# Moving the first tile's routing ahead of, and the last tile's output product behind, the seam between two phases

**Profile.** The page is one execution under the profiler, slowest core; times in us unless marked ns, Lnnn a source line. Parts: engine busy times, 40 slices in busy tenths (PEclk is TensorE's granted clock), DMA queues, the critical chain, the costliest instruction groups (busy, mean ns, idle before and its releaser), DMA issues.

```text
span 3890.2 us, 41786 instructions
## 1 busy us (share of the span) xinstructions
PE 3337.0 (86%) x11673; PEld 1828.2 (47%) x11673; DVE 2324.4 (60%) x4936; ACT 1387.1 (36%) x3803; POOL 1432.0 (37%) x1246
## 2 busy tenths in 40 slices
PE   5898999799995988897797798889779779878876
PEld 1798667455554543443353253344335325434432
DVE  4472421256654877578567657756856765775685
ACT  2240011134431444433433443443343344434333
POOL 0120311000000445544544554544454554454444
PEclk8999999899998999999999999999899999999998
DMA  8233631422325999999999999999999999999997
GB/s 315 82 102 141 222 128 45 163 93 86 97 75 205 414 425 427 414 427 419 411 427 420 420 410 426 427 406 427 417 405 427 420 425 408 421 426 415 426 427 330
DMA packets 211904, 1264.38 MB, mean 325 GB/s; under 512 B 26362, under 2 KB 51586, under 8 KB 75332
## 3 DMA queue, kind: packets, MB, share of 16 engines
q0 software_dynamic: 159824, 1114.89, 68.7%
q1 hardware_dynamic: 51844, 146.99, 10.8%
HBM read 1213.44 MB, written 48.35 MB: 324 GB/s over the span
## 4 chain that ended last, share of the span: by engine, by line
PE 25%; DMA 24%; DVE 7%; issue 6%; POOL 4%; ACT 3%; POOLq 0%; DVEq 0%; SPq 0%; ACTq 0%
DMA e_buf<-in_experts,e_idx 24%; PE ps L1893 20%; PE ps L1585 4%; POOL e_buf L1840 4%; DVE e_buf L1960 2%; ACT e_diag L1934 1%; DVE r_pos L1633 1%; DVE r_work L1638 1%; ACT e_wts L1932 1%; DVE r_iu L1633 1%; DVE r_row L1668 0%; DVE r_work L1667 0%; PE ps L1910 0%; DVE r_top L1629 0%; ACT e_acts L1931 0%
## 5 line engine op out<-in xcount | busy, mean ns | idle before, releaser
L1893 PE MATMUL ps<-e_buf,e_diag 128*128 128x512 f32 x4096 | 1955.0, 625 | 403.2 <-ACT e_diag L1934 333.7
L1840 POOL DMA_INDIRECT e_buf<-in_experts,e_idx x1024 | 1285.7, 1256 | 1263.3 <-PE ps L1893 1013.9
L1960 DVE SCALAR_TENSOR_TENSOR e_buf<-e_buf,e_h 128x1024 f32<-128x1024 f32 x1024 | 1240.5, 1225 | 799.0 <-DMA e_buf<-in_experts,e_idx 781.0
L1893 PEld LDWEIGHTS ps<-e_buf,e_diag 128*128 128x128 f32 x4096 | 774.4, 198 | 1507.9 <-issue 764.6
L1931 ACT ACTIVATE e_acts<-e_dots 128x1 f32<-128x1 f32 x1024 | 207.2, 202 | 1435.6 <-DVE e_buf L1960 1433.7
L1934 ACT ACTIVATE e_diag<-ident,e_wts 128x128 f32<-128x128 f32 x1024 | 411.0, 401 | 34.5
L1932 ACT ACTIVATE e_wts<-e_acts,e_gate 128x1 f32<-128x1 f32 x1024 | 301.5, 294 | 34.1 <-ACT e_acts L1931 1.0
L1585 PEld LDWEIGHTS ps<-r_h2T,r_wq 128*128 128x128 f32 x2304 | 269.7, 193 | 34.0 <-issue 34.0
L1585 PE MATMUL ps<-r_h2T,r_wq 128*128 128x128 f32 x2304 | 270.4, 276 | 3.0 <-DMA r_wq<-in_w_query 3.0
L1149 PE MATMUL ps<-xo_w_out,xo_catT 128*128 128x512 f32 (+1 forms) x576 | 254.7, 596 | 9.0 <-DMA xo_w_out<-in_w_out 7.5
L75 PE MATMUL ps<-p_wth,hT_high 128*128 128x512 f32 (+1 forms) x432 | 173.1, 401 | 10.9 <-PEq L461 10.9
(11 more groups left out here) (328 smaller groups left out, 2792.2 us busy)
## 6 DMA issues: line engine op xcount, KB each, us to landing
m_w<-in_w_mod SPq DMA_DIRECT2D x12, 2048.0 KB, 9.3
e_buf<-in_experts,e_idx POOLq DMA_INDIRECT x1024, 13.1
p_wt<-in_w_rows SPq DMA_DIRECT2D x6, 2048.0 KB
proj_d<-p_ev POOLq DMA_DIRECT2D x48, 256.0 KB, 2.3
x_zgv<-proj_d SPq DMA_DIRECT2D x8, 1536.0 KB, 6.3
p_w<-in_w_chan SPq DMA_DIRECT2D x20, 512.0 KB, 4.4
r_wq<-in_w_query SPq DMA_DIRECT2D x4, 2048.0 KB
xbc_d<-p_res POOLq DMA_DIRECT2D x12, 516.0 KB, 4.8
```

Of the source, the lines that this page charges most:

```text
L1840: return pool.indirect_dma_start(out=buf[s][:], out_offset=None, in_=io["experts"], in_offset=bass.IndirectOffsetOnAxis(ap=numbers, axis=0 ...
L1893: last = nc.tensor.matmul(g.bank(cols), diag[:, k % RING, :], buf[k % RING][:, D + cols * 512:D + (cols + 1) * 512], start=(k == 0), stop= ...
L1960: V.scalar_tensor_tensor(out=down, in0=down, scalar=1.0, in1=row, op0=ALU.mult, op1=ALU.mult, accum_out=out).then_inc(sem, 1)
```

**Starting point.**

| what | value |
|---|---|
| median of three runs | 3894.29 us (3891.82 to 3894.47) |
| the profiled execution | 3891.64 us, span 3890.2 us |
| busy: PE, DVE, ACT, POOL | 86%, 60%, 36%, 37% of the span |
| DMA, whole span | 325 GB/s mean |
| gathers (queue q0) | 1114.89 MB, 68.7% of 16 engines' span |
| one query block (`r_wq<-in_w_query`) | 2048 KB, four of them |
| one expert slot: gather issue, dot, products | 1256 ns, 1225 ns, 4 x 625 ns |
| longest parts of the chain that ended last | gathers' DMA 24%, expert sums on PE 20% |

**Task.**

```python
x = x + g1 * y                                   # y: mixer, ends in concat([y, o]) @ w_out
h = rmsnorm(x, norm_ffn[l]) * (1 + sc2) + sh2    # second norm
x = x + g2 * peer(h, ...)

def block_fn(xb):                                # peer, 128 rows at a time
    qd = (xb @ w_query).reshape(-1, 8, 2, 128)
    s1, s2 = qd[:, :, 0] . sub_keys1, qd[:, :, 1] . sub_keys2
    v1, i1 = top_k(s1, 16); v2, i2 = top_k(s2, 16)
    top_s, pos = top_k(v1 + v2 (all 256 pairs), 16)
    idx = (i1 * 128 + i2)[pos]; g = softmax(top_s)
    act = gelu(expert_down[idx] . xb)
    return sum_k (g * act)_k * expert_up[idx_k]
```

**Modification.** Arrays that the mixer and the experts use in turn are allocated once (`Kept`) and shared by name: the eight gather buffers are the memory of `w_out`; query block 0 lies on `dec`, `xdt` and `xend`, block 2 on `cat` and `catT`, block 3 on `x`, `x1`, `h2` and `junk`; only block 1 has memory of its own. Query block 0, the keys and tile 0's rows are loaded during the mixer's last tile; tile 0's transposes and the product of block 0 take the place of the last output product at the mixer's end. In the experts, TensorE forms block 1 and the scores of blocks 0 and 1, then the last tile's output product, two of its sixteen weight chunks at a time, each of which frees a gather buffer. Its residual stands behind the first half of tile 0's search, its norm and modulation on both sides of the first dots. Blocks 2 and 3 are loaded after x1 and h2 of the last tile have been stored, and tile 0's second half and tile 1's router get piece tables of their own.

```diff
+class Kept:                     # allocates; w_out, rows, wide, xs, chan, h2T
+        self.buf = [flat(self.w_out[:, 2 * s:2 * s + 2, :]) for s in range(RING)]
+        self.wq0, self.wq2, self.wq3 = query(wide[:]), query(flat(rows[:, 0:4, :])), query(flat(rows[:, 4:8, :]))
...
 # mix_prompt, sync
+            sp.wait_ge(y_ps, NT)
+            sp.wait_ge(su_ps, NT)
+            sp.dma_start(kept.wq0, io["w_query"][0]).then_inc(pre_wq, 16)
+            sp.wait_ge(gprod, NT)
+            sp.dma_start(kept.keys, io["sub_keys"]).then_inc(pre_keys, 16)
+            sp.wait_ge(y_used, NT)
+            sp.wait_ge(out.h2_stored, 32)
+            sp.dma_start(kept.router_h2, g.h2_d[0:P, :]).then_inc(pre_h2, 16)
             load_x(NT - 1)
...
 # mix_prompt, tensor
-            out.product(pe, NT, range(0, 2 * KD), False, P)
+            pe.wait_ge(pre_h2, 16)
+            pe.wait_ge(gs_ready, NT + 1)
+            turn_h2(g, kept.router_h2).then_inc(pre_T, 1)
+            pe.wait_ge(pre_wq, 16)
...
+            for m in range(4):
+                query_product(g, kept.wq0, kept.h2T, 0, m)
 # mix_prompt, scalar
-            for n in (NT - 1, NT):
-                out.norm2(act, n, P)
+            act.wait_ge(pre_T, 1)
+            keep_h2T(g, kept.h2T).then_inc(pre_kept, 1)
+            out.norm2(act, NT - 1, P)
 # mix_prompt, vector
             out.modulate(dve, NT - 1, False, P)
-            out.residual(dve, NT, False, P)
-            out.modulate(dve, NT, False, P)
...
 # Router
+    def tensor_first(self, pe):
...
+        for b in (1, 2, 3):
+            pe.wait_ge(self.wq_in[b], 16)
+            for m in range(4):
+                last = query_product(g, self.wq[b], self.h2T, b, m)
+                if m == 3:
+                    last.then_inc(self.q_ps, 1)
+                if m % 2:
+                    yield
+                if m == 1 and b != 2:
+                    self.tensor_scores(pe, 0, b - 1)
+                    yield
+            if b != 2:
+                self.tensor_scores(pe, 0, b)
+                yield
...
-FIRST_ACT_PIECES = {6: 1}
-FIRST_DVE_PIECES = {0: 4, 1: 4, 2: 4, 3: 4, 4: 3, 5: 3, 7: 1}
+OWN_PE_PIECES = {2: 1, 3: 1, 4: 1, 5: 1, 6: 1, 8: 1}
+OWN_ACT_PIECES = {4: 1, 6: 1, 7: 1, 9: 1, 14: 1}
+OWN_DVE_PIECES = {7: 3, 8: 2, 10: 3, 11: 4, 12: 5, 13: 5, 15: 1}
+NEXT_PE_PIECES = {q: 1 for q in range(9, 22)}
+NEXT_ACT_PIECES = {q: 1 for q in (10, 12, 14, 15, 17, 18, 20, 21, 22, 23, 30)}
+NEXT_DVE_PIECES = {16: 3, 17: 2, 18: 3, 19: 3, 20: 4, 21: 4, 22: 3, 24: 4, 25: 4, 26: 4, 27: 4, 28: 4, 29: 3, 31: 1}
...
 # experts, sync
-            sp.dma_start(rt.h2[:], g.h2_d[0:P, :]).then_inc(rt.h2_in, 16)
-            rt.load_constants(sp)
+            sp.sem_inc(rt.h2_in, 16)
+            rt.load_weights(sp, 1)
+            sp.wait_ge(l_x1, 1)
+            sp.dma_start(g.x1_d[SEQ - P:SEQ, :], x1).then_inc(l_stored, 16)
+            sp.wait_ge(l_h2, 1)
+            sp.dma_start(g.h2_d[SEQ - P:SEQ, :], last_h2).then_inc(l_stored, 16)
+            sp.wait_ge(l_stored, 32)
+            rt.load_weights(sp, 2)
+            rt.load_weights(sp, 3)
...
 # experts, gpsimd, first_tile
+                    if k < RING:
+                        wait_apart(pool, l_prod, k + 1)
...
 # experts, tensor
-            drive(rt.tensor(pe, 0), 99)
+            own = rt.tensor_first(pe)
+            drive(own, 4)
+            for s in range(RING):
+                for k in (2 * s, 2 * s + 1):
+                    for cols in range(2):
+                        last = nc.tensor.matmul(g.bank(cols), kept.catT[:, k, :], kept.w_out[:, k, cols * 512:(cols + 1) * 512],
+                                                start=(k == 0), stop=(k == 2 * KD - 1))
+                last.then_inc(l_prod, 1)
+            pe.wait_ge(l_gated, 1)
...
 # experts, scalar
-            drive(own, 10)
+            drive(own, 5)
+            act.wait_ge(l_x1, 1)
...                             # Square with its sum, Ln, Exp as in norm2
+            A(last_r[:], last_ms[:, 1:2], ACT.Exp, scale=-0.5).then_inc(l_r, 1)
 # experts, vector
             drive(own, 34)
-            dve.wait_ge(fin.consts_in, 32)
+            dve.wait_ge(l_prod, RING)
+            V.tensor_tensor(x1, g.ps[:, 0:D], kept.gate1, ALU.mult).then_inc(l_gated, 1)
+            dve.wait_ge(l_gated, 1)
+            V.tensor_tensor(x1, x1, kept.x, ALU.add).then_inc(l_x1, 1)
...                             # modulate_last: waits for l_r, scale and shift, l_h2
+                    if first and k == 1:
+                        modulate_last()
```

More of the change, by code:

```diff
@@ L1077, in projections, with __init__ @@
         row_mem.close()
+class Kept:
+    def __init__(self, g, st):
+        sb = lambda n, s: st.enter_context(g.nc.sbuf_tensor("k_" + n, s, F32))
+        flat = lambda ap: ap.rearrange("p a b -> p (a b)")
+        self.w_out, rows = sb("w_out", [P, 2 * KD, D]), sb("rows", [P, 11, D])
+        wide, xs, chan = sb("wide", [P, 4 * D]), sb("xs", [P, D]), sb("chan", [P, (NXBC + NQK) * P])
+        self.h2T = sb("h2T", [P, KD, P])
+        self.cat, self.catT = flat(rows[:, 0:2, :]), flat(rows[:, 2:4, :]).rearrange("p (k r) -> p k r", r=P)
+        self.x, self.x1, self.h2, self.junk, self.gate1, self.scale2, self.shift2 = (rows[:, 4 + n, :] for n in range(7))
+        self.dec = wide[:, 0:2 * D].rearrange("p (h t) -> p h t", t=P)
+        self.xdt, self.xend = (wide[:, (2 + n) * D:(3 + n) * D].rearrange("p (h c) -> p h c", c=HP) for n in range(2))
+        self.xs = xs[:].rearrange("p (h c) -> p h c", c=HP)
+        self.xbc = chan[:, 0:NXBC * P].rearrange("p (c t) -> p c t", t=P)
+        self.qk = chan[:, NXBC * P:(NXBC + NQK) * P].rearrange("p (c t) -> p c t", t=P)
+        self.buf = [flat(self.w_out[:, 2 * s:2 * s + 2, :]) for s in range(RING)]
+        query = lambda ap: ap.rearrange("p (k c) -> p k c", c=512)
+        self.wq0, self.wq2, self.wq3 = query(wide[:]), query(flat(rows[:, 0:4, :])), query(flat(rows[:, 4:8, :]))
+        self.router_h2, self.keys = xs[:], chan[:, 0:2 * PH * P].rearrange("p (u c) -> p u c", c=P)
+        self.fin_x1, self.fin_gate2, self.fin_y = (rows[:, 8 + n, :] for n in range(3))
 class Output:
-    def __init__(self, g, st, pre):
+    def __init__(self, g, st, pre, kept):
         nc = g.nc
@@ L1088, in __init__ @@
         sem = lambda n: g.sem(pre + n)
[L1089 to L1092, removed]
+        self.w = kept.w_out
+        self.cat, self.catT, self.x, self.x1, self.h2 = kept.cat, kept.catT, kept.x, kept.x1, kept.h2
+        self.junk, self.gate1, self.scale2, self.shift2 = kept.junk, kept.gate1, kept.scale2, kept.shift2
         self.ms, self.r = sb("ms2", [P, 2]), sb("r2", [P, 1])
-        self.gate1, self.scale2, self.shift2 = sb("gate1", [P, D]), sb("scale2", [P, D]), sb("shift2", [P, D])
         self.w_in, self.gate1_in, self.rest_in = sem("w_out_in"), sem("gate1_in"), sem("rest_in")
@@ L1203, in store, with mix_prompt @@
         eng.dma_start(g.h2_d[rows, :], self.h2[0:rs, :]).then_inc(self.h2_stored, 16)
-def mix_prompt(g):
+def mix_prompt(g, kept):
     nc, io = g.nc, g.io
@@ L1214, in mix_prompt @@
         sem = lambda n: g.sem("x_" + n)
[L1215 to L1218, removed]
+        out = Output(g, st, "xo_", kept)
+        xbc, qk, dec, xs, xdt, xend = kept.xbc, kept.qk, kept.dec, kept.xs, kept.xdt, kept.xend
+        zgv, cum = sb("zgv", [P, 3, D]), sb("cum", [P, GH, P])
+        pre_h2, pre_wq, pre_keys, pre_T, pre_kept = (sem("pre_h2"), sem("pre_wq"), sem("pre_keys"), sem("pre_T"),
+                                                     sem("pre_kept"))
         b_rows, cb = sb("b_rows", [P, 2, P]), sb("cb", [P, 2, P])
@@ L1280, in _ @@
             sp.dma_start(io["gla_p"], GS[:].rearrange("p h c -> p (h c)")).then_inc(s_out, 16)
+            sp.wait_ge(out.x_in, 16 * (NT + 1))
+            sp.wait_ge(pre_keys, 16)
             sp.wait_ge(s_out, 32)
@@ L1285, in _ @@
             out.store(pool, 0, SEQ, NS)
-            with pool.Fori(0, NT) as n:
+            with pool.Fori(0, NT - 1) as n:
                 out.store(pool, n + 1, n * P, P)
-            pool.wait_ge(out.x1_stored, 16 * (NT + 1))
-            pool.wait_ge(out.h2_stored, 16 * (NT + 1))
+            pool.wait_ge(out.x1_stored, 16 * NT)
+            pool.wait_ge(out.h2_stored, 16 * NT)
         @block.tensor
@@ L1372, in _ @@
                 tile(n, 3)
-            out.product(pe, NT, range(0, 2 * KD), False, P)
+            pe.wait_ge(pre_h2, 16)
+            pe.wait_ge(gs_ready, NT + 1)
+            turn_h2(g, kept.router_h2).then_inc(pre_T, 1)
+            pe.wait_ge(pre_wq, 16)
+            pe.wait_ge(out.catT_kept, 2 * (NT + 1))
+            pe.wait_ge(pre_kept, 1)
+            for m in range(4):
+                query_product(g, kept.wq0, kept.h2T, 0, m)
         @block.scalar
@@ L1519, in _, with turn_h2, keep_h2T, query_product @@
             out.modulate(dve, NT - 1, False, P)
-            out.residual(dve, NT, False, P)
-            out.modulate(dve, NT, False, P)
+def turn_h2(g, h2):
```

(154 more changed lines are left out.)

**Predicted.** The prediction took the kernel from 1280 us on as bound by DMA engines at 426 GB/s. Gathers 39 us earlier, less 14 for moved bytes and 4 for bubbles, gave 21 us earlier: 3873 us, range 3859 to 3886.

**After the run.** The kernel now needs 0.53% more time.

The changed kernel takes 3914.54 us (median; 3912.08 to 3916.76) against 3893.91 us before, 20.6 us more: a ratio of 1.0053, 95% interval 1.0041 to 1.0064.

The account below looks back on a forecast made before the run.

Parts of the forecast that it names:

- The step that failed: From 1280 us to the end: DMA-bound at 426 GB/s, so gather start and bytes sharing the engines set the end.
- The start: Expert block's start: product, residual, norm off the chain (28 us) and block 0, keys ready (11 us): gathers 39 us earlier.
- The moved bytes: Among the gathers: query blocks 2 and 3, two stores, two constants, some 6 MB, now share full engines, costing 14 us.
- The gaps: Expert stage: TensorE waits in order for query blocks 2 and 3; gathers in flight cover most, leaving 4 us of bubbles.
- way to a slower kernel: First tile: waits for blocks 2 and 3 and next router starve gathers 25 us each, about 3902 us; slower: chance 0.05.

**Why the prediction was wrong.**

The forecast was 3873 us, 21 us faster: 39 us from an earlier start of the expert gathers, less 14 us for bytes that move in among them, less 4 us of gaps. The measured kernel is 20.6 us slower.

**The main cause is where the gather buffers now begin, not the reordering.** The change lays the eight 8 KB buffers on the output weights, which begin 160 bytes past a multiple of 256, while the old buffers began on one. With 96 unused bytes ahead of the shared array, which put the buffers back on a multiple of 256, the changed kernel took 3879.85 us instead of 3914.54: the start costs it 34.7 us. The old kernel with its buffers moved 160 bytes and nothing else took 3927.22 us, 32.8 us more than without. A later tile takes 329.0 us instead of 324.9 in the first pair and 329.3 instead of 324.8 in the second; 4.1 to 4.5 us in each of eight tiles make 33 to 36 us. From 1600 to 1720 us, at the same busy share of 1.01, the DMA engines moved 421 GB/s in the changed kernel and 427 with its buffers back on the boundary, 419 in the old kernel with moved buffers and 426 without.

**The step that failed** is the one that carried the time after the first tile over unchanged: "the end is therefore set by when the expert gathers begin and by how many bytes share the engines with them". It took the rate of the saturated engines, 426 GB/s, as a constant of the stage. The diff says in its first class that the buffers move, and the forecast put the move at nothing, without a reason. In a stage that is bound by DMA for some 2600 us, a rate 1.2% lower (422 against 427 GB/s from 1280 to 1320 us) is some 30 us, more than the 14.5 us that the changed kernel gains with its buffers on the boundary.

The Trainium skill (DMA: Bandwidth & Descriptors, How a descriptor splits into AXI transactions) says that a descriptor which does not start on a 256-byte boundary begins with a transaction from the boundary below it, and that the bytes fetched but not used still cost beats. It says this of reads; here the end that is off the boundary is the one written. The direction agrees: all three remainders tried made the kernel 33 to 45 us slower. The order does not. By the page's count (32 bytes a beat) an estimate for 8192 bytes is 257 beats from 32 past, 261 from 160 and 263 from 224, against 256; the runs measured 44.6, 32.8 and 42.1 us for these, so the cost here does not follow that count.

**The rest of the sum**, judged on the run with the buffers on the boundary, which is the changed kernel without the cost of their start: 14.5 us were gained where 21 were forecast, and 3879.85 us lies inside the range of 3859 to 3886. That is in part luck, since two of the three terms were off:

- *The start, forecast 39 us earlier for the first gather and the ninth:* the first came 37.2 us earlier there (1206.71 against 1243.94) and the ninth 32.2 (1236.75 against 1268.99); in the changed kernel they came 36.4 and 31.4 us earlier. What is missing up to the first gather shows in the changed kernel's rows: VectorE's search began at 1189.78 instead of the forecast 1187. The load of query block 1 took 7.82 us, and block 1's first 32 product instructions 5.39 us where the next 32 took 3.74. TensorE had stood 13.34 us for that load, its granted clock was 0.50 from 1174 to 1186 us (the lower level, 1.2 GHz), and it was back at 1.00 (2.4 GHz) from 1187 on. The other 5 us lie between the first gather and the ninth, 30.0 us apart where it was 25.0: the forecast said that the displaced residual and norm delay the first dots and took nothing off for it. The residual's two operations on VectorE (1.2 us each) put the first dot 19.3 us behind the first gather instead of 16.9, and with the norm ahead of it on ScalarE the first diagonal began 5.7 us after that dot's start instead of 3.2.
- *The moved bytes, forecast 14 us:* between the ninth gather and that of slot 59 (slots counted from 0), the lead with the buffers on the boundary shrank from 32.2 us to 18.5 (1368.95 against 1387.49), 13.7 us. This term held in size; no run moved the bytes alone.
- *The gaps, forecast 4 us for TensorE's wait for query blocks 2 and 3:* no such wait shows in TensorE's rows; from 1233 to 1380 us each of its idle times ended with a slot's diagonal. One gap alone is larger, and has another cause. GpSimd stood 13.34 us before the gather of slot 60 for numbers that VectorE computes in pieces between the dots. The change runs that search behind the dot groups 7 to 15, where the kernel before ran it behind groups 0 to 7, and there GpSimd did not wait for it. In the changed kernel's stretch from 1360 to 1400 us the DMA engines moved 338 GB/s against 422 in a full one: 3.4 MB, about 8 us. The wait is the same with the buffers on the boundary (13.35 us, 343 GB/s).

These terms now give 32 - 14 - 8 = 10 us against 14.5 measured; where the other 4 to 5 us come from stays open.

The forecast's way to a slower kernel, gathers starved in the first tile, did not decide the result either: the changed kernel was still 4.7 us ahead at the start of tile 2, and lost 21 us over the five tiles after that.

**What to carry to other kernels.**

When a change shares or moves an array that DMA fills in a saturated stage, work out its start address before and after, and its remainder by 256 first; moving this kernel's buffers by 32 to 224 bytes cost 33 to 45 us, more than the 21 us that the reordering was forecast to give. When tiles that a change does not touch become longer by the same share, look for a rate, not for a wait: compare GB/s at a full busy share. And a gain that is won once at the start is weighed against anything that is paid in every tile.

**What the runs showed of the hardware.**

DMA engines that the profile shows as fully busy are not at a fixed rate: from 1600 to 1720 us the same gathers of 8 KB rows moved 426 and 427 GB/s into buffers on a multiple of 256 bytes, and 419 and 421 into buffers 160 bytes past one, at the same busy share of 1.01. The cost is not in proportion to the remainder: 32 bytes past cost 44.6 us, 160 cost 32.8, and 224 cost 42.1. No other remainder was run.
